# State sums of a Mamba-2 branch: two x tiles per sum, as three fp32r products of high and low parts

**Profiler page.** The page is one execution under the profiler, slowest core; times in us unless marked ns, Lnnn a source line. Parts: engine busy times, 40 slices in busy tenths (PEclk is TensorE's granted clock), DMA queues, the critical chain, the costliest instruction groups (busy, mean ns, idle before and its releaser), DMA issues.

```text
span 612.1 us, 12827 instructions; the slowest of 8 cores (609.7 to 612.1 us)
## 1 busy us (share of the span) xinstructions
PE 598.5 (98%) x4594; PEld 582.4 (95%) x4594; DVE 335.5 (55%) x656; ACT 191.8 (31%) x315; POOL 108.1 (18%) x114
## 2 busy tenths in 40 slices
PE   6999999999999999999999999999999999999995
PEld 6998789999999999999999999999999999999995
DVE  2667987474343377465647547564643664654112
ACT  1449732332424242124412112441232252401012
POOL 0000101111110131133213103321311340120001
PEclk9999999999999999999999999999999999999998
DMA  8999736565325334454433435443344533869992
GB/s 226 326 340 302 232 92 230 179 224 177 110 87 164 93 124 130 130 173 134 129 126 130 130 128 162 141 130 130 130 129 131 159 119 104 262 219 292 298 293 74
DMA packets 28733, 105.39 MB, mean 172 GB/s; under 512 B 3680, under 2 KB 5504, under 8 KB 28032
## 3 DMA queue, kind: packets, MB, share of 16 engines
q1 hardware_dynamic: 28384, 104.06, 53.2%
q10 hardware_dynamic: 288, 0.52, 0.4%
HBM read 99.72 MB, written 4.85 MB: 171 GB/s over the span
## 4 chain that ended last, share of the span: by engine, by line
PE 93%; DVE 2%; DMA 1%; issue 1%; ACT 1%; DVEq 0%; SPq 0%; ACTq 0%
PE xp L1219 36%; PE ob L1201 32%; PE xp L1201 5%; PE m L1255 4%; PE m L1248 2%; DMA h_t<-x_own 1%; PE ob L1156 1%; PE m L1332 1%; PE ob L1171 1%; PE xp L1171 1%; PE xp L1156 1%; PE xp L1159 1%; PE xp L1176 1%; PE ob L1176 1%; PE ob L1159 1%
## 5 line engine op out<-in xcount | busy, mean ns | idle before, releaser
L1201 PE MATMUL ob<-u_own,raw 128*128 128x129 f32 (+1 forms) x1376 | 170.9, 278 | 4.4 <-DVE u_own L746 4.1
L1201 PEld LDWEIGHTS ob<-u_own,raw 128*128 128x128 f32 x1376 | 163.5, 193 | 8.0 <-issue 7.8
L701 POOL TENSOR_TENSOR row_lo<-raw,row_hi 128x256 fp32r<-128x256 f32 x80 | 70.1, 877 | 387.6 <-ACT row_hi L548 387.5
L1219 PE MATMUL xp<-u_hi,row_hi 128*128 128x344 f32 x480 | 108.4, 334 | 0.0
L1219 PE MATMUL xp<-u_hi,row_lo 128*128 128x344 f32 x480 | 101.7, 320 | 0.0
L1219 PE MATMUL xp<-u_lo,row_hi 128*128 128x344 f32 x480 | 101.7, 320 | 0.0
L872 DVE SCALAR_TENSOR_TENSOR room<-room,par_sb 128x1028 f32<-128x1028 f32 x60 | 83.7, 1395 | 25.3 <-ACT room L568 21.1
L548 ACT ACTIVATE row_hi<-raw 128x256 fp32r<-128x256 f32 x80 | 33.0, 414 | 192.7 <-PE xp L1219 192.7
L1219 PEld LDWEIGHTS xp<-u_lo,row_hi 128*128 128x128 f32 x480 | 80.8, 188 | 0.0
L1219 PEld LDWEIGHTS xp<-u_hi,row_lo 128*128 128x128 f32 x480 | 80.4, 188 | 0.0
L1219 PEld LDWEIGHTS xp<-u_hi,row_hi 128*128 128x128 f32 x480 | 77.2, 189 | 0.0
(11 more groups left out here) (275 smaller groups left out, 642.9 us busy)
## 6 DMA issues: line engine op xcount, KB each, us to landing
raw<-w_main SPq DMA_DIRECT2D x80, 640.0 KB, 4.0
raw<-w_out SPq DMA_DIRECT2D x44, 512.0 KB, 5.6
raw<-w_head SPq DMA_DIRECT2D x23, 512.0 KB, 10.7
x_row_sb<-x_row SPq DMA_DIRECT2D x4, 896.0 KB, 14.6
kv_room<-cs_rows SPq DMA_DIRECT2D x4, 512.0 KB, 6.2
kv_room<-mem SPq DMA_DIRECT2D x1, 1024.0 KB, 13.9
own<-keys SPq DMA_DIRECT2D x1, 1024.0 KB, 5.8
own<-vals SPq DMA_DIRECT2D x1, 1024.0 KB, 7.4
```

The costliest lines, as they stand in the source:

```text
L701: pool.tensor_tensor(row_lo[r][:], raw[t % RAW_SLOTS][:, KT * P:], row_hi[r][:].bitcast(F32), ALU.subtract).then_inc(row_low, 1)
L1201: mm = pe.matmul(bank(t)[:, 0:n], raw[t % RAW_SLOTS][:, k * P:(k + 1) * P], v, start=k == 0 and first_out(t), stop=k == KT - 1 and last_ou ...
L1219: mm = pe.matmul(xp[:, p, 0:PIECE], wt, u[:, k, p * PIECE:(p + 1) * PIECE], start=k == 0 and n == 0, stop=k == KT - 1 and n == 2)
```

**Starting point.**

- time, median of 3 runs: 613.63 us (613.38 to 613.88)
- the profiled execution's own time: 613.93 us
- its span, slowest core: 612.1 us (cores: 609.7 to 612.1)
- TensorE matmul busy: 598.5 us, 98%
- VectorE busy: 335.5 us, 55%
- ScalarE busy: 191.8 us, 31%
- GpSimd busy: 108.1 us, 18%
- chain that ended last: TensorE 93%, of which the state sums (L1255) 4%

**Computes.**

```python
xbc = jax.nn.silu(causal_conv(sxbc, buf_s, conv_s_w, conv_s_b))
xs, bm, cm = jnp.split(xbc, [SSM_INNER, SSM_INNER + SSM_GROUPS * SSM_STATE], axis=-1)
...
xdt = xf * dtf[..., None]
decay = jnp.exp(cs[:, :, -1:] - cs)
st = jnp.einsum('bclgn,bclghp->bcghpn', bf, xdt * decay[..., None])
```

**Change tried.** Two neighbouring x tiles of a group are summed together. The turned x is split into a high part of fp32r (ScalarE copies `xw`) and a low part (VectorE subtracts); B is split by VectorE as it is evicted. The sum is B high times x high, B high times x low and B low times x high, each 256 columns wide, over seven chunks. `xw` now holds one half of a tile at a time, the sum stands one step later, and it and its copy to `h_t` come once for each two tiles. The normalisation's scratch room is laid out anew, and the scratch set aside for dynamic DMA is set to 1,024.

```diff
-def at_state(b): return at_conv(b) + (4 if b < LAST_X else 6)
+def at_state(b): return at_conv(b) + (5 if b < LAST_X else 7)
...
+def pairs_before(b):
+    return x_tiles_before(b) // 2
+def ends_pair(b):
+    return 0 <= X_TILES[b] < ZT and X_TILES[b] % 2 == 1
...
-    nc = bass.Bass("TRN2", target_bir_lowering=False)
+    nc = bass.Bass("TRN2", target_bir_lowering=False, dynamic_dma_scratch_size=1024)
...
-        room = sb("room", [P, 2 * ROW + 2 * PRE])
+        room = sb("room", [P, 2 * ROW])
...
+        b_hi, b_lo = (sb(n, [P, PRE], F32R) for n in ("b_hi", "b_lo"))
+        xw = sb("xw", [P, 4 * P])
+        x_hi, x_lo = (sb(n, [P, NPC, 2, P], F32R) for n in ("x_hi", "x_lo"))
...
+            def high_turned(b, half):
+                m = x_tiles_before(b)
+                c0, c1 = (0, 4) if half == 0 else (4, NPC)
+                act.wait_ge(xw_kept, 2 * (b - 1) + half + 1)
+                if pairs_before(b):
+                    act.wait_ge(st_done, pairs_before(b))
+                act.activation(x_hi[:, c0:c1, m % 2, :], xw[:, 0:(c1 - c0) * P].rearrange("p (c d) -> p c d", d=P), ACT.Copy).then_inc(x_high, 1)
...
+                for b in range(1, NX):
+                    for half in range(2):
+                        if s == at_turn(b, half) + 1 and X_TILES[b] < ZT:
+                            high_turned(b, half)
...
             def keep_turned(b, half):
-                if x_tiles_before(b):
-                    dve.wait_ge(st_done, x_tiles_before(b))
                 src = m0[:, 0:(c1 - c0) * P]
                 if n >= ZT:
-                    dve.tensor_copy(b_tok[:, c0 * P:c1 * P], src).then_inc(xw_kept, 1)
+                    if pairs_before(b):
+                        dve.wait_ge(st_done, pairs_before(b))
+                    part = slice(c0 * P, c1 * P)
+                    dve.tensor_copy(b_hi[:, part], src).then_inc(b_high, 1)
+                    dve.wait_ge(b_high, 2 * (n - ZT) + half + 1)
+                    dve.tensor_tensor(b_lo[:, part], src, b_hi[:, part].bitcast(F32), ALU.subtract).then_inc(xw_kept, 1)
                 else:
                     dve.wait_ge(decay_ready, 2)
-                    dve.tensor_tensor(xw[:, c0 * P:c1 * P].rearrange("p (c h d) -> p c h d", h=2, d=HD),
+                    if x_tiles_before(b) or half:
+                        dve.wait_ge(x_low, 2 * x_tiles_before(b) + half)
+                    dve.tensor_tensor(xw[:, 0:(c1 - c0) * P].rearrange("p (c h d) -> p c h d", h=2, d=HD),
...
+            def low_turned(b, half):
+                m = x_tiles_before(b)
+                c0, c1 = (0, 4) if half == 0 else (4, NPC)
+                dve.wait_ge(x_high, 2 * m + half + 1)
+                dve.tensor_tensor(x_lo[:, c0:c1, m % 2, :], xw[:, 0:(c1 - c0) * P].rearrange("p (c d) -> p c d", d=P),
+                                  x_hi[:, c0:c1, m % 2, :].bitcast(F32), ALU.subtract).then_inc(x_low, 1)
...
-                    if s == at_state(b) + 1 and X_TILES[b] < ZT:
+                    if s == at_state(b) + 1 and ends_pair(b):
                         n = X_TILES[b]
-                        dve.wait_ge(st_done, x_tiles_before(b + 1))
-                        dve.tensor_copy(h_t[:, n * P:(n + 1) * P], m0[:, 384:512]).then_inc(st_read, 1)
+                        dve.wait_ge(st_done, pairs_before(b + 1))
+                        dve.tensor_copy(h_t[:, (n - 1) * P:(n + 1) * P], m0[:, 256:512]).then_inc(st_read, 1)
...
                 for b in range(1, NX):
                     if s == at_conv(b):
                         row_taps(b)
+                for b in range(1, NX):
+                    for half in range(2):
+                        if s == at_turn(b, half) + 1 and X_TILES[b] < ZT:
+                            low_turned(b, half)
...
             def sum_state(b):
                 pe.wait_ge(xw_kept, 2 * b)
-                for c in range(NPC):
-                    mm = pe.matmul(m0[:, 384:512], chunk(b_tok, c), chunk(xw, c), start=c == 0, stop=c == NPC - 1)
+                pe.wait_ge(x_low, 2 * x_tiles_before(b + 1))
+                for n, (bt, x) in enumerate(((b_hi, x_hi), (b_hi, x_lo), (b_lo, x_hi))):
+                    for c in range(NPC):
+                        mm = pe.matmul(m0[:, 256:512], chunk(bt, c), x[:, c, :, :], start=n == 0 and c == 0, stop=n == 2 and c == NPC - 1)
                 mm.then_inc(st_done, 1)
...
-                    if s == at_state(b) and X_TILES[b] < ZT:
+                    if s == at_state(b) and ends_pair(b):
                         sum_state(b)
```

More of the change, by code:

```diff
@@ L279, in build_program @@
         kv_room = sb("kv_room", [P, 4096])
-        room = sb("room", [P, 2 * ROW + 2 * PRE])
+        room = sb("room", [P, 2 * ROW])
+        with nc.sbuf_tensor("norm_room", [P, ROW + NM], F32) as norm_room:
+            pass
+        b_hi, b_lo = (sb(n, [P, PRE], F32R) for n in ("b_hi", "b_lo"))
+        xw = sb("xw", [P, 4 * P])
+        x_hi, x_lo = (sb(n, [P, NPC, 2, P], F32R) for n in ("x_hi", "x_lo"))
         rs_row = sb("rs_row", [P, ROW])
@@ L333, in build_program @@
         x_raw, cv = room[:, 0:ROW], room[:, ROW:2 * ROW]
-        b_tok, xw = room[:, 2 * ROW:2 * ROW + PRE], room[:, 2 * ROW + PRE:]
-        n_even, n_odd, n_t0 = room[:, 0:ROW], room[:, ROW:2 * ROW], room[:, 2 * ROW:3 * ROW]
+        n_even, n_odd, n_t0 = room[:, 0:ROW], room[:, ROW:2 * ROW], norm_room[:, 0:ROW]
         n_t = [n_t0, n_t1[:]]
-        rs_own, rs_mem = rs_row[:, PRE:], room[:, 3 * ROW:3 * ROW + NM]
+        rs_own, rs_mem = rs_row[:, PRE:], norm_room[:, ROW:]
         chunk = lambda v, c: v[:, c * P:(c + 1) * P]
@@ L384, in build_program @@
         turned, xw_kept, st_done, st_read = (sem(n) for n in ("turned", "xw_kept", "st_done", "st_read"))
+        b_high, x_high, x_low = (sem(n) for n in ("b_high", "x_high", "x_low"))
         att_scored, att_biased, att_exp, att_normed = (sem(n) for n in ("att_scored", "att_biased", "att_exp", "att_normed"))
@@ L1244, in turn_prefix @@
                     pe.wait_ge(mem_root, 2)
-                if half == 0 and x_tiles_before(b):
-                    pe.wait_ge(st_read, x_tiles_before(b))
+                if half == 0 and pairs_before(b):
+                    pe.wait_ge(st_read, pairs_before(b))
                 for c in range(*((0, 4) if half == 0 else (4, NPC))):
@@ L1326, in ssd @@
                     pe.wait_ge(ssd_mixed, 2 * (g + 1))
-                    pe.wait_ge(st_read, 4 * (g + 1))
+                    pe.wait_ge(st_read, 2 * (g + 1))
                     for pair in range(HG // 2):
@@ L1422, in _ @@
                     ssd(g, s)
-            pe.wait_ge(st_read, ZT)
+            pe.wait_ge(st_read, ZT // 2)
             pe.wait_ge(res_summing, KT - 2)
```

**Forecast.** TensorE, busy throughout 300 to 450 us, was taken to bound the kernel. Eight pairs saving 0.60 us each give 4.8 us; with 0.4 us allowed for waits, 613.6 - 4.4 = 609.2 us, between 607.6 and 612.0.

**After the run.** Run time went up by 2.4%.

| | before | after |
|---|---|---|
| time, median | 613.75 us (613.38 to 614.68, 4 runs) | 629.0 us (628.2 to 629.49, 4 runs) |
| ratio, 95% interval | | 1.0242 (1.023 to 1.0254) |
| span of the slowest core in the profile | 612.1 us | 626.5 us |
| TensorE matmul busy | 598.5 us | 596.6 us |
| VectorE busy | 335.5 us | 364.2 us |

A forecast was written before the change was run, and what follows sets the result against it.

The forecast's parts named there:

- TensorE's saving: State sum: two fp32 tiles at 3.12 us become 21 fp32r products at 2.52 us; eight pairs save 4.8 us.
- about two microseconds of slack: Second half's subtraction, behind taps ending at 310.80 us, has about two microseconds before the sum, just before products of 313.61.
- 0.4 us in all for waits: Allowance over the whole run for new waits, set against the 4.8 us saving.
- The size of a subtraction: VectorE's low part of x: some 0.6 us per half of 512 columns, estimated from 1.23 us of 1032 columns.
- The way named to the other side: Added VectorE work delays the next row tile's eviction: 0.7 us for each of 16 tiles, 620 us; chance of slower 0.07.

**Why the prediction was wrong.**

The kernel was forecast at 609.2 us, faster by 4.4 us, and took 629.0 us, slower by 2.4%, about 15 us.

**Main cause.** The split of x puts a subtraction of 28.7 us in all on VectorE, which runs its instructions in the program's order, and TensorE now stops for it. With the subtraction alone left out (the same 21 products, the low part's seven taking the high part) the kernel took 1.6 us more than before instead of 14.9 us, so 13.3 us come from it. The largest piece is direct: in seven of eight pairs the sum stood waiting for the low part, 8.4 us in all. In six of them, 7.3 us, the second half's subtraction was queued behind the next tile's convolution taps; the seventh is the last tile, which has no taps behind it. With that half's split moved ahead of the taps, and nothing else changed, the kernel took 621.5 us, 7.0 us over before instead of 14.9 us, and only the last tile's wait, 1.1 us, was left.

**TensorE's saving: right.** An fp32 sum of one tile was put at 1.56 us and goes with 1.55 us of its step. The sum of a pair was put at 2.52 us and adds 2.49 us to a step without a wait. Eight pairs save 8 x (2 x 1.56 - 2.50) = 5.0 us of TensorE work; 4.8 us was forecast.

**The step that failed: "about two microseconds of slack", and "0.4 us in all for waits".** The forecast held that the second half's subtraction, behind the taps, would be done about two microseconds before the sum needs it. That was wrong in two ways.

First, the slack was read, in the step of 302 to 309 us of the kernel before, with the old sum still in place. The sum stood there from 307.41 to 308.97, ahead of the next step's products; once it is gone from there, what follows comes 1.56 us earlier. In the changed kernel the subtraction of that step ended 1.08 us before TensorE came to the place of the sum.

Second, it was read from this one step, where the taps begin 3.68 us after the own products. That step has no scan work. In a step with it, ScalarE does the scan's exponentials and two table loads before it begins the convolution, and in the trace of the kernel before the taps begin 287.79 - 281.12 = 6.67 us after the own products: 3.0 us later, more than the slack. This could have been read beforehand; before the change nothing on TensorE's way hung on the end of the taps within that step. The changed kernel shows the consequence: own products at 288.52, taps until 293.88, subtraction until 294.89, sum at 295.03 after a wait of 1.63 us. Four of the six waits behind taps (2.35, 1.63, 1.63 and 0.87 us) are in steps where ScalarE's scan work held up the taps: VectorE stood idle for the convolution's begin for 2.9, 3.9, 3.9 and 1.8 us there, and for 0.7 us in the other two.

**The size of a subtraction: off too.** It was put at 0.6 us for a half of 512 columns and took 0.69 us in 14 of 16 tiles. The smaller half, 384 columns, took 0.54 us alone, 1.08 us beside a GpSimd subtraction of 256 columns and 2.74 us beside a GpSimd product of 1,024 columns. In the other two of the six waits (0.35 and 0.42 us) the taps were on time, and the subtraction took this 2.74 us; in the longest, 2.35 us, a GpSimd product of that size drew the three taps out from 4.36 to 6.29 us, as it had in the kernel before (6.52 us). So about 2.7 of the 7.3 us stand beside GpSimd's work. That is read from durations; no run left the GpSimd product out.

**What the forecast did not see: the old place of the sum was worth something.** In the steps with scan work, the fp32 sum kept TensorE busy for 1.57 us while ScalarE came round to evicting the gate tile. One step later, it no longer does. The kernel before with only this move (fp32 sums as they were) was 2.0 us slower and had the gate tile's waits of the changed kernel, 2.0 us there and 2.4 us here. That is part of why, with the low part left out, the kernel was still 1.6 us slower than before (0.9 us without the copy to the high part too) although TensorE had 5.0 us less to do: in the steps with scan work TensorE arrived earlier and waited 2.3 us for the gate tile and 1.9 us for the row tile's eviction. With only the move, where TensorE had not yet saved anything, there was no such wait for an eviction.

**The way named to the other side: real, but second.** A late eviction of the row tile was priced at 0.7 us for each of 16 tiles, 620 us in all. It came at four tiles only, three in steps with scan work and the last, 4.8 us; 2.3 us of such waits stayed with the subtraction left out.

**The sum.** On the slowest core, from the first row product to the last product: 14 waits of 16.3 us, 14 x 0.23 = 3.2 us for starting again after them (a step with a wait of 2.35 us was 2.58 us longer than the same step without it), less 5.0 us of work and the 0.5 us that the one wait before cost, makes 14.0 us; 534.3 us after against 520.5 us before is 13.8 us. On four of the eight cores the stretch was 1.5 us longer still, about 535.8 us: that is the clock, below.

**What stays open.** Beside the kernel before, moving the first half's subtraction behind the next eviction gave 4.8 us, moving the second half's split ahead of the taps 7.9 us, both together 4.9 us. Both together left 1.3 us of the waits for the low part and 3.0 us of those for the eviction, but made VectorE late with what follows the taps (evictions of own products, 4.1 us of new waits). So place is the larger part of the cost, but not all of it, and an order that gives the whole saving back was not found.

**What to carry to other kernels.**

When TensorE is the limit, work moved from it to an engine with 45% of idle time is not free: ask in which step that engine ends last, and read the slack there, not in a typical step, and with the old work already taken out. A product that stands between two waits may be filling time; take it out or move it, and see first what was ready when. Splitting an operand costs a dependent chain over two engines for every tile. Here its last link was queued behind long work; taking it from there gave back half of the loss, and none of the moves made the split pay.

**What the runs showed of the hardware.**

Two things. First, VectorE and GpSimd slow each other. The timeline of the changed kernel, all engines: the subtraction of 384 columns, both inputs in SBUF, beside a GpSimd product:

```profile
333.84 3.37 POOL L733 TENSOR_TENSOR kv_room<-kv_room,own_q 128x1024 f32<-128x1024 f32 x1
...
334.88 2.74 DVE L928 TENSOR_TENSOR x_lo<-xw,x_hi 128x384 fp32r<-128x384 f32 x1
```

It ends 0.4 us after GpSimd's product, and takes 2.74 us instead of 0.54 us. The product that reads the turned half from PSUM (L918, 512 columns) has one input in SBUF and took 0.69 us all 16 times, also at 322.63, where a GpSimd subtraction of 256 columns (L727) ran beside it from 322.61. That subtraction took 0.72 us there, and 1.20 us at 332.67 beside the taps, which read two inputs from SBUF. The Trainium skill, "SBUF — State Buffer", section "Who interferes with whom", says that a VectorE instruction with two inputs in SBUF contends with a GpSimd instruction that reads SBUF, and that one with at most one does not, outside the 2-port performance modes; this trace agrees, 2.74 us and 0.69 us.

Second, a short wait can cost more than itself. The longest wait of TensorE for the low part, 2.33 to 2.35 us, is the same on all cores, but behind it the granted clock fell on four of the eight. The windows view of two cores of the changed kernel, the 4 us that begin at the end of the wait: core 1 at a mean of 0.57, so most of it at the lower of the two levels (1.2 and 2.4 GHz):

```profile
225.00:229.00 4.00, 4.00 (x21) 4.00 (x22) 3.38 (x12) 0.89 (x3) 0.74 (x1) 0.57 0.00 0
```

The same view of core 2, at full clock:

```profile
226.00:230.00 4.00, 4.00 (x34) 4.00 (x35) 3.38 (x13) 0.94 (x3) 0.74 (x1) 1.00 0.00 0
```

That is the 1.5 us by which the stretch from the first row product to the last product is longer on those four cores. With the first half's subtraction moved behind the next eviction this wait was 1.0 us, and all eight cores kept a clock of 1.00 behind it.
